# Input gates of a gated linear recurrence: Sigmoid rewritten as Tanh, with one added pass on VectorE

### What is the reference?

```python
def rg_lru(x, wa, ba, wx, bx, lam):
    r = sigmoid(einsum('bshi,hij->bshj', xh, wa) + ba)
    i = sigmoid(einsum('bshi,hij->bshj', xh, wx) + bx)
    log_a = -LRU_C * r * softplus(-lam)        # LRU_C = 8
    a = exp(log_a)
    mult = sqrt(-expm1(2.0 * log_a))
    b = mult * (i * x)
    # h[t] = a[t] * h[t-1] + b[t], along the tokens
```

### What does the change do?

sigmoid(z) = (1 + tanh(z/2)) / 2. Both gates are now taken as Tanh with scale 0.5 and a halved bias, which one new ScalarE operation prepares for all blocks. For r the "one plus" goes into the bias of Exp and of Tanh and the half into the constants sp8. For i the "one plus" is a new VectorE pass over lru_i (128x1024, in place), which GpSimd's product now waits for through the new semaphore lru_open; the half goes into the root as scale 0.25.

```diff
+        gate_bias = sb("gate_bias", [P, 2 * NH])
...
                 def gated_input(l):
-                    pool.wait_ge(lru_sig, LRU_GATE_STEPS * (l + 1))
+                    pool.wait_ge(lru_open, l + 1)
                     nc.gpsimd.tensor_tensor(lru_i[:], lru_i[:], xc[l % 3][:], ALU.mult).then_inc(lru_ix, 1)
...
-                    nc.scalar.activation(lru_r[:], gate_r_ps[:], ACT.Sigmoid, bias=par[:, LRU_BA + l:LRU_BA + l + 1]) \
+                    if l == 0:
+                        act.wait_ge(lru_bias, 1)
+                    nc.scalar.activation(lru_r[:], gate_r_ps[:], ACT.Tanh, bias=gate_bias[:, l:l + 1], scale=0.5) \
                         .then_inc(lru_sig, 1)
...
-                        nc.scalar.activation(lru_i[:, HALF * f:HALF * (f + 1)], gate_i_ps[f], ACT.Sigmoid,
-                                             bias=par[:, LRU_BX + l:LRU_BX + l + 1]).then_inc(lru_sig, 1)
+                        nc.scalar.activation(lru_i[:, HALF * f:HALF * (f + 1)], gate_i_ps[f], ACT.Tanh,
+                                             bias=gate_bias[:, NH + l:NH + l + 1], scale=0.5).then_inc(lru_sig, 1)
...
-                    nc.scalar.activation(lru_a[:], lru_r[:], ACT.Exp, scale=sp8[:, 1, l:l + 1]).then_inc(lru_exp, 1)
-                    nc.scalar.activation(lru_r[:], lru_r[:], ACT.Tanh, scale=sp8[:, 0, l:l + 1]).then_inc(lru_exp, 1)
+                    nc.scalar.activation(lru_a[:], lru_r[:], ACT.Exp, scale=sp8[:, 1, l:l + 1],
+                                         bias=sp8[:, 1, l:l + 1]).then_inc(lru_exp, 1)
+                    nc.scalar.activation(lru_r[:], lru_r[:], ACT.Tanh, scale=sp8[:, 0, l:l + 1],
+                                         bias=sp8[:, 0, l:l + 1]).then_inc(lru_exp, 1)
...
-                    nc.scalar.activation(lru_r[:], lru_r[:], ACT.Sqrt).then_inc(lru_root, 1)
+                    nc.scalar.activation(lru_r[:], lru_r[:], ACT.Sqrt, scale=0.25).then_inc(lru_root, 1)
...
+                nc.scalar.activation(gate_bias[:], par[:, LRU_BA:LRU_BA + 2 * NH], ACT.Copy, scale=0.5) \
+                    .then_inc(lru_bias, 1)
...
+                def lru_opened(l):
+                    dve.wait_ge(lru_sig, LRU_GATE_STEPS * (l + 1))
+                    nc.vector.tensor_scalar(lru_i[:], lru_i[:], 1.0, None, ALU.add).then_inc(lru_open, 1)
...
-                    step(nc.vector.tensor_scalar(sp8[:, 0, :], acc[:, GATES:], LRU_C, None, ALU.mult))
-                    step(nc.vector.tensor_scalar(sp8[:, 1, :], acc[:, GATES:], -LRU_C, None, ALU.mult))
+                    step(nc.vector.tensor_scalar(sp8[:, 0, :], acc[:, GATES:], LRU_C / 2, None, ALU.mult))
+                    step(nc.vector.tensor_scalar(sp8[:, 1, :], acc[:, GATES:], -LRU_C / 2, None, ALU.mult))
...
                     if l >= 2:
+                        lru_opened(l - 2)
                         lru_mult(l - 2)
...
                 level64(0)
+                lru_opened(NH - 1)
                 lru_mult(NH - 1)
```

More of the change, by code:

```diff
@@ L367, in build @@
         level_mm, level_act, level_dve = sem("level_mm"), sem("level_act"), sem("level_dve")
-        lru_gated, lru_sig, lru_exp, lru_sq, lru_root = (
-            sem(n) for n in "lru_gated lru_sig lru_exp lru_sq lru_root".split())
+        lru_bias, lru_gated, lru_sig, lru_open, lru_exp, lru_sq, lru_root = (
+            sem(n) for n in "lru_bias lru_gated lru_sig lru_open lru_exp lru_sq lru_root".split())
         lru_ix, lru_m, lru_b, lru_h = sem("lru_ix"), sem("lru_m"), sem("lru_b"), sem("lru_h")
```

### What did one profiled run look like?

How to read it: one execution, slowest core, us unless ns; L and a number is a source line. 1 busy time by engine, 2 the same in 40 slices (tenths; PEclk the granted TensorE clock), 3 DMA queues, 4 the chain that set the end, 5 groups by cost and what they waited for, 6 DMA issues and landing times.

```text
span 609.5 us, 8753 instructions; the slowest of 8 cores (600.0 to 609.5 us)
## 1 busy us (share of the span) xinstructions
PE 544.4 (89%) x3295; PEld 420.4 (69%) x3295; DVE 400.8 (66%) x696; ACT 340.3 (56%) x536; POOL 269.2 (44%) x217
## 2 busy tenths in 40 slices
PE   3569999999899989999999897999999999998883
PEld 1135777887788867666676665887877878787661
DVE  1797478777978996787777858455556464545323
ACT  3633456655565462877777765265554554545531
POOL 0765343434243549899678824063203021223340
PEclk9779999999999979999999999799999999896995
DMA  8502336442554412231212010215211320131200
GB/s 208 191 0 70 104 106 179 144 134 88 181 183 146 122 45 77 77 113 43 59 44 53 2 41 1 85 35 157 76 42 49 114 51 1 42 139 35 104 1 34
DMA packets 38457, 51.49 MB, mean 84 GB/s; under 512 B 25552, under 2 KB 27024, under 8 KB 38416
## 3 DMA queue, kind: packets, MB, share of 16 engines
q1 hardware_dynamic: 38416, 50.94, 27.1%
HBM read 47.22 MB, written 3.70 MB: 84 GB/s over the span
## 4 chain that ended last, share of the span: by engine, by line
PE 48%; DVE 20%; ACT 13%; POOL 6%; DMA 6%; issue 6%; SPq 1%; ACTq 0%; DVEq 0%; POOLq 0%
PE pp L1467 10%; PE pp L1445 9%; POOL w_lo L580 6%; PE pair L1664 4%; PE pair L1483 4%; PE pair L1784 3%; PE pp L1593 3%; DVE work L1011 3%; PE pair L1800 3%; DVE pair L1142 3%; ACT w_hi L673 3%; DVE work L1156 2%; DMA keys<-in_wab 2%; PE pair L1805 2%; DMA work<-in_w_q 2%
## 5 line engine op out<-in xcount | busy, mean ns | idle before, releaser
L580 POOL TENSOR_TENSOR w_lo<-w_raw,w_hi 128x1024 fp32r<-128x1024 f32 x33 | 79.1, 2396 | 166.7 <-ACT w_hi L673 166.7
L1445 PE MATMUL pp<-hT_hi,w_hi 128*128 128x512 f32 x256 | 106.1, 414 | 7.8 <-DVE hT_lo L1019 3.7
L1445 PE MATMUL pp<-hT_hi,w_lo 128*128 128x512 f32 x256 | 101.4, 396 | 0.0
L1445 PE MATMUL pp<-hT_lo,w_hi 128*128 128x512 f32 x256 | 101.0, 395 | 0.0
L580 POOL TENSOR_TENSOR w_lo<-work,w_hi 128x1024 fp32r<-128x1024 f32 x16 | 38.2, 2386 | 95.3 <-ACT w_hi L673 95.3
L858 ACT ACTIVATE work<-pair 128x128 f32<-128x128 f32 x64 | 17.8, 278 | 97.2 <-PE pair L1800 97.2
L1445 PEld LDWEIGHTS pp<-hT_hi,w_hi 128*128 128x128 f32 x256 | 48.8, 190 | 26.3 <-issue 7.5
L673 ACT ACTIVATE w_hi<-w_raw 128x1024 fp32r<-128x1024 f32 x41 | 43.2, 1054 | 29.4 <-PE pp L1445 14.4
L1467 PE MATMUL pp<-hT_hi,w_hi 128*128 128x512 f32 x128 | 56.2, 439 | 2.3 <-DVE work L1075 1.6
L1445 PEld LDWEIGHTS pp<-hT_lo,w_hi 128*128 128x128 f32 x256 | 48.8, 191 | 10.9 <-issue 1.7
L1445 PEld LDWEIGHTS pp<-hT_hi,w_lo 128*128 128x128 f32 x256 | 49.0, 191 | 10.3
(11 more groups left out here) (230 smaller groups left out, 1331.9 us busy)
## 6 DMA issues: line engine op xcount, KB each, us to landing
work<-in_w_o SPq DMA_DIRECT2D x11, 512.0 KB, 3.3
grams<-in_xT SPq DMA_DIRECT2D x8, 512.0 KB, 11.9
w_raw<-in_w_k SPq DMA_DIRECT2D x8, 512.0 KB, 4.7
w_raw<-in_w_z SPq DMA_DIRECT2D x8, 512.0 KB, 4.5
work<-in_w_z SPq DMA_DIRECT2D x8, 512.0 KB, 3.7
work<-gc_rows SPq DMA_DIRECT2D x8, 512.0 KB, 5.0
w_raw<-in_w_x SPq DMA_DIRECT2D x8, 512.0 KB, 3.9
w_raw<-in_w_v SPq DMA_DIRECT2D x8, 512.0 KB, 4.0
```

The lines of the kernel that those rows point to most:

```text
L580: nc.gpsimd.tensor_tensor(w_lo[buf][:], w_raw[RAWS[unit][0]][:], w_hi[buf][:].bitcast(F32), ALU.subtract).then_inc(lo_split[buf], 1)
L1445: mm = nc.tensor.matmul(dst[:, cols], w[buf][:, d * P:(d + 1) * P], h[:, d, cols], start=(r == 0), stop=(r == PASSES * KT - 1))
```

### How long did it take before?

| | us |
|---|---|
| median of 3 runs | 607.93 |
| profiled execution, own time | 611.35 |
| profiled execution, span of the slowest core | 609.5 |
| spans of the eight cores | 600.0 to 609.5 |
| busy: TensorE / VectorE / ScalarE / GpSimd | 544.4 / 400.8 / 340.3 / 269.2 |
| stretch of the recurrence's blocks in the span | about 245 to 373 |
| TensorE busy in 245 to 310, and in 310 to 370 | 61.93 and 54.40 |

### What did the forecast say?

Each block's dependence loop was taken to set the pace until TensorE's matmuls did, after 0.74 us: five blocks give 3.7 us, the others 0.3, so 607.9 less 4.0 is 603.9 us, range 601.0 to 609.5.

### Did it help?

New time over old: 0.9924, so faster.

The kernel takes 0.9924 of the time before, with a 95% interval of 0.9907 to 0.9942: faster by 0.6 to 0.9%. The two kernels ran side by side 22 times; the medians of all runs were 606.89 us after and 611.01 us before, and the ratio leaves out runs in which the cores of one die ran at a lower clock and took longer. On the 607.93 us that the prediction started from, 0.9924 is 603.3 us; predicted were 603.9. The profiled execution took 607.28 us, its slowest core 605.5 us (core 0), the eight cores 596.1 to 605.5.

What follows compares the result with a forecast made beforehand.

Steps and rivals of the forecast that it cites:

- The loop can't give all of the load back, since TensorE has only 0.74 us of slack: Recurrence loop per block: one 1.28 us load goes, but TensorE's matmuls cap the gain at about 0.74 us.
- The pass costs about 0.6 us and is held behind GpSimd's low weights: New VectorE pass over 128x1024: estimated 0.6 us, held until w_lo ends at 311.60, ending between 312.2 and 312.8.
- The square goes next, before GpSimd's product: VectorE after the pass: square ends at 313.4 to 314.1 instead of 315.07, loop 1.0 to 1.7 us shorter.
- the way to the other side: GpSimd's product beats VectorE's square: square 0.6 to 1.2 us later, 4 to 8 us over seven blocks; slower, chance 0.16.
- Five of eight blocks at 0.74 us give 3.7; the others together 0.3: Sum over the eight blocks: 3.7 us plus 0.3 for early and last blocks, 4.0 us off 607.9.
- counted as neutral: Early blocks (GpSimd behind with its inverse) and the last (held by VectorE's value taps): 0.3 us together.

### Why was the prediction right in time and wrong in where the time lies?

**The cause of the gain.** Writing the gates as Tanh takes one 1.28 us table load out of every block, between the gate and Exp. With the load alone gone, and no pass added (which leaves out the "one plus" of gate i), the kernel takes 0.983 of before (0.977 to 0.990); with the pass alone, and the load kept, 1.003 (1.000 to 1.006); with both, which is the change, 0.992 (0.991 to 0.994). In the stretch of the recurrence, before's 147.2 us become 139.6 with the load gone and 143.75 with both: the load gives 7.6 us, the pass takes back 4.1. These are medians over the eight cores of one profiled execution each. Part of what the pass takes back goes with the clock of TensorE: with both, a core spends 10.9 us of the stretch at 1.2 GHz, with the load alone gone 4.0 (means of eight cores). At half the rate that is an estimated 3.4 us.

Below, block l is the time from the transpose of block l - 1 to that of block l, the transpose being the first matmul of TensorE that waits for a block's scan.

**The loop can't give all of the load back, since TensorE has only 0.74 us of slack.** Right in kind, for blocks 3 to 5. In blocks 4 and 5 the transposes came 15.45 and 15.08 us apart and now come 14.50 us apart, which is the sum of TensorE's matmuls; the chain of waits there has nothing but TensorE in it. They gave 0.95 and 0.58 us, in each case 0.2 more than the idle time in front of their transposes (0.74 and 0.37). Exp itself starts 1.49 us sooner behind the transpose (4.10 us instead of 5.59), so about half of what the load freed is unused in these blocks.

**The pass costs about 0.6 us and is held behind GpSimd's low weights.** Right: 0.69 us where nothing holds it, 1.85 us by its record where the low weights are being formed. In the late blocks it costs nothing in time, as with and without it they take 14.50 us.

**The square goes next, before GpSimd's product.** Right, in blocks 3 to 6, and this was the fork on which the sign hung. In one late block the square is issued at 309.33 us and the product at 309.49. With the pass put in and the load kept, the product went first, the square was held 1.35 us and blocks 4 and 5 took 15.7 us. That is the way to the other side that the prediction named at 4 to 8 us over seven blocks (its "about 613 us" is the low end of the 612 to 616 that this adds up to); with the load kept, the pass did make the stretch 4.1 us longer. But the reason for the good order was not the pass: without it, Exp is ready early enough for the square to be waiting when the low weights end, and it still goes first. The order alone, forced by a wait with the load kept, brought these blocks to 14.97 us only.

**Five of eight blocks at 0.74 us give 3.7; the others together 0.3.** This step failed, though its total of 4.0 us came near. The 0.74 us was the idle time before the transpose of block 4, and it was put in for five blocks. On the same core the transposes of blocks 1, 2, 3 and 5 had others:

```profile
275.35 0.33 PE L1574 MATMUL pair<-consts,work 128*128 128x128 f32 x1 [0.68 <-DVE work L1156]
...
291.26 0.33 PE L1574 MATMUL pair<-consts,work 128*128 128x128 f32 x1 [1.21 <-DVE work L1156]
...
306.08 0.33 PE L1574 MATMUL pair<-consts,work 128*128 128x128 f32 x1
...
336.60 0.33 PE L1574 MATMUL pair<-consts,work 128*128 128x128 f32 x1 [0.37 <-DVE work L1156]
```

Block 6 has no wait in front of its transpose but one in its middle, where TensorE waits for an operation (zz) that ScalarE does behind the root; first before, then after:

```profile
348.20 0.59 PE L1593 MATMUL pp<-zz,grams 32*32 32x32 f32 x13 [2.31 <-ACT zz L829]
```

```profile
342.45 0.59 PE L1606 MATMUL pp<-zz,grams 32*32 32x32 f32 x13 [1.14 <-ACT zz L834]
```

By medians over the cores, blocks 2 to 6 changed by +0.76, -0.24, -0.95, -0.58 and -0.33 us, 1.3 us less in all; block 0 gave 1.2; block 1, counted as neutral, lost 2.1; block 7, the last and counted as neutral too, became 2.1 us shorter. Medians don't add up: these come to 2.5 us, the median of the whole stretch is 3.5 us shorter (the mean 3.0), and from its first to its last matmul a core is 4.3 us faster (587.4 to 583.1), so some 0.8 us lie outside the stretch. That the total met the forecast is in good part luck.

- *Block 1* lost because GpSimd could not follow. It works through a fixed list between two products: rows of the inverse, a copy, low weights. Block 0 had become 1.2 us shorter while its product, which now waits for the pass and then for the square, ended 1.5 us later (12.2 instead of 10.7 us behind the first gates). So the next product came at 11.4 us behind the transpose instead of 8.3, and TensorE waited 2.8 to 3.2 us instead of 0.7. With GpSimd's inverse steps cut (most of their columns left out), and all else of the change in place, block 1 took 14.50 us and the kernel 0.985 of before. One core of the kernel before shows the same chain: its block 0 took 17.4 us, its next product came at 11.5 and block 1 took 17.55.
- *Block 2* goes with that wait a second time: on five of eight cores the clock went down from 2.4 to 1.2 GHz for 3.4 to 6.8 us right behind it, the product got in ahead of the square (square 3.4 us), and the block took 16.6 to 18.0 us; on the other three it took 14.6. Without the wait no core showed the drop there.
- *Block 0* gave 1.2 us in every kernel that was tried, with the load and without, since in all of them the square no longer stood behind a whole product. That is the order's work, not the load's.
- *Block 6* gained 1.2 us by its shorter wait (2.31 us before, 1.14 after, 0.55 with the load alone gone). That shows in full on the one core whose clock stayed up (14.26 instead of 15.43 us); on the seven others the clock fell for 3.4 us behind the wait, as it did before on four of eight (for 3.4 to 6.8 us).
- *The last block* did not gain through its loop, as foreseen: its square takes 3.1 us now (1.23 before) because the product gets in first, and its scan starts 18.4 us behind the transpose, as before. The 2.1 us go with the clock: its stretch takes 31.3 to 32.0 us on cores that spend 1.1 to 4.1 us of it at the lower level and 34.1 to 35.1 us on those with 6.8 to 8.9 us. Before, one core of eight was among the short ones, after four. Short ones stand in kernels with the load and without, and what decides it is open.

### What carries over to other kernels?

A table load inside a loop of dependences is worth its 1.28 us only up to the slack of the engine beside it; here blocks with 0.74 and 0.37 us of slack gave 0.95 and 0.58. Read that slack block by block and not from one block, and from every wait inside the block, not only from the one before its first instruction. Before shortening a block, look at the engine with a fixed list of its own beside it: if its work between two hand-overs fills the block, the gain of one block comes back as a wait in the next. And an operation added to save another has a price to be read beside the saving: here the pass took back 4.1 of 7.6 us. Whether another place for it would cost less was not tried.

### What did the hardware show that was not expected?

- Between GpSimd and a VectorE operation with two SBUF inputs, the one already waiting goes first when the other ends, even if GpSimd's next operation is ready at the same instant: with the load gone and no pass, the square was issued at 309.50, the low weights ended at 309.94, the square ended at 311.03, and the product, issued at 309.90, took 3.40 us instead of 2.41. The Trainium skill, "SBUF — State Buffer", section "Who interferes with whom", says of the two engines' shared port pair that the order of issue, not the shape of the operation, decides who blocks; these rows agree, as the square was issued 0.40 us before the product.
- The same holds for tiny operations. The multiplication of 128x8 elements behind the square takes 0.16 us where nothing holds it (at 316.24 in the kernel before) and 1.11 us beside GpSimd's product in after.
- Taking out one table load moved Exp by 1.49 us, 0.2 us more than the 1.28 us of the load's row; in after, Exp starts 0.1 us before the operation in front of it has ended, which behind a load it could not. The Trainium skill, "ScalarE: Activation LUTs", section "What ACT_TABLE_LOAD costs", puts a switch at about 2.66 us with a drain; here the measured 1.49 us decides.
- Exp with a bias operand beside its scale operand takes 1.235 us, as against 1.154 without.
- A wait of TensorE of about 3 us was followed by the lower clock level in five of eight cores and not in the other three, with nearly the same wait in all (2.8 to 3.2 us). Over the seven profiled kernels, the clock fell in the block behind it on 14 of the 27 cores that waited 2.8 to 3.2 us before the transpose of block 1, and on one of the 29 that waited 0 to 2.2 us. What tells them apart was not found.
